# Retention by pairs of heads: 512-column value and swish projections, chunks of 1024 words, loops written out

**Trace summary.** How to read it: one execution, slowest core, us unless ns; L and a number is a source line. 1 busy time by engine, 2 the same in 40 slices (tenths; PEclk the granted TensorE clock), 3 DMA queues, 4 the chain that set the end, 5 groups by cost and what they waited for, 6 DMA issues and landing times.

```text
span 796.4 us, 11616 instructions
## 1 busy us (share of the span) xinstructions
PE 589.8 (74%) x4469; PEld 421.5 (53%) x4469; DVE 250.7 (31%) x437; ACT 198.5 (25%) x296; POOL 13.3 (2%) x28
## 2 busy tenths in 40 slices
PE   3999999999999999977491491491591590690695
PEld 3999999999999999773140140140140230230231
DVE  6675675866664455573001001001001000000001
ACT  5454544466554443230010000010000000000002
POOL 3000000000000000010000000000000000000000
PEclk9999999999999999979596696596696695795699
DMA  8749568355586555889999999999999999999995
GB/s 237 224 137 282 148 194 236 83 170 158 158 238 199 185 176 193 339 357 394 424 429 429 424 427 430 424 430 427 427 427 429 426 427 429 424 430 426 427 417 208
DMA packets 94200, 255.85 MB, mean 321 GB/s; under 512 B 8800, under 2 KB 70240, under 8 KB 81888
## 3 DMA queue, kind: packets, MB, share of 16 engines
q1 hardware_dynamic: 91952, 255.35, 83.5%
q10 hardware_dynamic: 2224, 0.17, 0.2%
HBM read 254.45 MB, written 1.05 MB: 321 GB/s over the span
## 4 chain that ended last, share of the span: by engine, by line
PE 66%; DMA 29%; DVE 2%; ACT 1%; issue 1%; SPq 1%; POOLq 0%; POOL 0%; DVEq 0%; ACTq 0%
PE ps L1092 65%; DMA ring<-in_w_down 28%; DMA gain<-in_g_mix 1%; ACT work L608 1%; DVE hn L751 1%; SPq L484 0%; DVE work L932 0%; PE ps L1171 0%; PE ps L1195 0%; DVE hT L759 0%; DVE split L727 0%; DVE hn L1070 0%; ACT hn L667 0%; SPq L356 0%; DVE work L1009 0%
## 5 line engine op out<-in xcount | busy, mean ns | idle before, releaser
L1092 PE MATMUL ps<-store,work 128*32 128x512 f32 x128 | 73.0, 732 | 174.6 <-DMA ring<-in_w_down 173.9
L1092 PE MATMUL ps<-ring,work 128*32 128x512 f32 x896 | 185.8, 613 | 1.6 <-DVE work L1009 0.9
L727 DVE TENSOR_TENSOR split<-ring,split 128x768 fp32r<-128x768 f32 (+2 forms) x132 | 120.8, 932 | 93.0 <-ACT split L560 92.6
L1092 PE MATMUL ps<-hT,split 128*128 128x256 f32 x1152 | 142.9, 286 | 1.8 <-DVE hT L759 1.8
L1092 PEld LDWEIGHTS ps<-hT,split 128*128 128x128 f32 x1152 | 141.3, 195 | 2.9 <-issue 2.3
L560 ACT ACTIVATE split<-ring 128x768 fp32r<-128x768 f32 (+2 forms) x132 | 107.2, 824 | 120.6 <-PE ps L1092 97.5
L1092 PEld LDWEIGHTS ps<-store,work 128*32 128x32 f32 x128 | 15.7, 130 | 224.0 <-DMA ring<-in_w_down 163.3
L1092 PE MATMUL ps<-split,hT 128*128 128x256 f32 (+2 forms) x672 | 106.5, 316 | 0.0
L1092 PEld LDWEIGHTS ps<-split,hT 128*128 128x128 f32 x672 | 98.1, 190 | 4.4 <-issue 0.5
L1009 DVE COPY work<-ps 128x512 f32<-128x512 f32 x8 | 5.5, 692 | 255.6 <-PE ps L1092 255.6
L1092 PE MATMUL ps<-hT_slot,work 128*32 128x512 f32 x128 | 73.0, 732 | 0.0
(11 more groups left out here) (181 smaller groups left out, 479.2 us busy)
## 6 DMA issues: line engine op xcount, KB each, us to landing
ring<-in_w_up SPq DMA_DIRECT2D x24, 2048.0 KB, 34.6
ring<-in_w_gate SPq DMA_DIRECT2D x18, 2048.0 KB, 25.0
ring<-in_w_in SPq DMA_DIRECT2D x96, 192.0 KB, 4.1
mid<-in_w_up SPq DMA_DIRECT2D x8, 2048.0 KB, 34.2
oRT_slot<-in_w_down SPq DMA_DIRECT2D x7, 2048.0 KB, 26.2
store<-in_w_down SPq DMA_DIRECT2D x7, 2048.0 KB, 17.3
hT_slot<-in_w_down SPq DMA_DIRECT2D x7, 2048.0 KB, 21.7
ring<-in_w_in SPq DMA_DIRECT2D x96, 128.0 KB, 2.4
```

What stands on the lines that cost most here:

```text
L727: dve.tensor_tensor(split[:, s, 1, 0:n], raw(s, n), split[:, s, 0, 0:n].bitcast(F32), ALU.subtract).then_inc(lo_ready, 1)
L1092: return pe.matmul(o, lhsT=l, rhs=r, start=start, stop=stop, skip_group_check=shared)
```

**Timings so far.**

- median of 3 executions: 797.5 us (797.45 to 798.38)
- profiled execution: 798.17 us, span 796.4 us
- busy over the span: PE 74%, PEld 53%, DVE 31%, ACT 25%, POOL 2%
- mean granted TensorE clock: 0.874
- HBM traffic: 321 GB/s over the span
- 180 to 240 us (retention): PE busy 60.00 of 60.00 us, DVE 38.91, ACT 34.31, DMA share 0.58 and 0.81, clock 1.00
- 360 to 380 us (experts): PE busy 15.05 of 20.00 us, DMA share 0.97, 394 GB/s, clock 0.94

**Task.**

```python
yr = retention_chunkwise(qr.reshape(B, S, RET_HEADS, RET_KEY_DIM),     # 4 heads, key 128
                         kr.reshape(B, S, RET_HEADS, RET_KEY_DIM),
                         vr.reshape(B, S, RET_HEADS, RET_VALUE_DIM))   # value 256
mu = jnp.mean(yr, axis=-1, keepdims=True)
var = jnp.mean(jnp.square(yr - mu), axis=-1, keepdims=True)
yr = ((yr - mu) * lax.rsqrt(var + EPS)).reshape(B, S, RET_V_WIDTH)
o_ret = (jax.nn.silu(gr_swish.astype(jnp.float32)) * yr).astype(x.dtype)

merged = (jax.nn.sigmoid(gate_a) * (o_attn @ w_attn_branch[layer])
          + jax.nn.sigmoid(gate_r) * (o_ret @ w_ret_branch[layer]))
x = x + merged @ w_out[layer]
```

**Modification.** Retention works on two heads at a time. Value and swish quads have 512 weight columns for each of the two token tiles, and all three quads have chunks of 1024 words. The loops over heads, one on each of the five engines, are written out for two pairs. Each pair's scores, products, norm, swish and turn are of double size; the turn of zeros is gone, and PSUM banks are given out anew.

```diff
@@
         resid_f = take(T)
         dist = take(T)
         take = carve([0])
-        qkR = take(2 * T).rearrange("p (a t) -> p a t", a=2)
-        vR = take(TT * RV).rearrange("p (a n) -> p a n", a=TT)
-        attR = take(3 * P)
-        swish = take(TT * RV).rearrange("p (a n) -> p a n", a=TT)
+        qkR = take(4 * T).rearrange("p (a t) -> p a t", a=4)
+        attR = [take(3 * P) for _j in range(2)]
+        vR, swish = (mid[:, a:a + TT * 2 * RV].rearrange("p (a n) -> p a n", a=TT) for a in (0, TT * 2 * RV))
         take = carve([3072])
-        oR = take(TT * RV).rearrange("p (a n) -> p a n", a=TT)
+        oR = take(TT * 2 * RV).rearrange("p (a n) -> p a n", a=TT)
         take = carve([0])
         merged = take(KT * T).rearrange("p (k t) -> p k t", k=KT)
         mtmp = take(2 * T).rearrange("p (k t) -> p k t", k=2)
@@
 
         GI = D // 256
         Q_RET = 3 * PAIRS
-        Q_GATE = Q_RET + 3 * RET_HEADS
+        TWOS = RET_HEADS // 2
+        Q_GATE = Q_RET + 3 * TWOS
         Q_ATTN = Q_GATE + GI
         Q_WRET = Q_ATTN + PAIRS // CH
         Q_OUT = Q_WRET + 2 * RET_HEADS // CH
         QUADS = Q_OUT + KT // CH
-        W_A, W_R, W_G, W_B = 2 * NG * P, 2 * RV, 2 * 512, D
+        W_A, W_R, W_G, W_B = 2 * NG * P, 4 * RV, 2 * 512, D
 
         def raw(s, n):
             return ring[:, 0, s * RAW:s * RAW + n]
@@
             with sp.Fori(1, PAIRS) as i:
                 load_pair(i)
 
-            with sp.Fori(0, RET_HEADS) as i:
-                load_quad(Q_RET + 3 * i, columns_of(qk_v, 2, RK, i))
-                load_quad(Q_RET + 1 + 3 * i, plain_columns(COL_RV, RV, i))
-                load_quad(Q_RET + 2 + 3 * i, plain_columns(COL_RG, RV, i))
+            for i in range(TWOS):
+                load_quad(Q_RET + 3 * i, columns_of(qk_v, 2, 2 * RK, i))
+                load_quad(Q_RET + 1 + 3 * i, plain_columns(COL_RV, 2 * RV, i))
+                load_quad(Q_RET + 2 + 3 * i, plain_columns(COL_RG, 2 * RV, i))
 
             sp.sem_inc(gate_loaded, 64)
             with sp.Fori(0, GI) as i:
@@
             link(pool.memset(ident_b[:, :], 0.0))
             pool.affine_select(out=ident_b[:, :], in_=ident_b[:, :], compare_op=ALU.not_equal, fill=1.0, base=0,
                                pattern=[[-1, NP]], channel_multiplier=1).then_inc(const_ready, 1)
-            with pool.Fori(0, RET_HEADS) as i:
-
+            for i in range(TWOS):
                 pool.wait_ge(rvar, i + 1)
-                pool.tensor_tensor(out=rstdR[:, :], in0=meanvar[:, :, 1], in1=half_neg[:, 0:TT],
+                pool.tensor_tensor(out=rstdR[:, :], in0=meanvar[:, :, 1], in1=half_neg[:, :],
                                    op=ALU.pow).then_inc(rrstd, 1)
             inv_root(1)
             inv_root(2)
@@
                 attention(i, W_A)
             attention(PAIRS - 1, W_R)
 
-            def retention(i, n_next):
+            def turned_high(i):
+                act.wait_ge(roT_done, i + 1)
+                act.activation(oRT[:, 0, 4 * i:4 * i + 4, :].rearrange("p a t -> p (a t)"), banks(4),
+                               ACT.Copy).then_inc(roT_hi, 1)
+
+            for i in range(TWOS):
                 for s in range(CH):
                     high(Q_RET + 1 + 3 * i, s, W_R)
                 act.wait_ge(chunk_used, CH * (Q_RET + 1 + 3 * i))
-                act.activation(qkR.rearrange("p a t -> p (a t)"), bank(0), ACT.Copy).then_inc(rqk_ev, 1)
-
-                act.wait_ge(roT_done, i + 1)
-                act.activation(oRT[:, 0, bass.ds(2 * i, 2), :].rearrange("p a t -> p (a t)"), bank(5),
-                               ACT.Copy).then_inc(roT_hi, 1)
+                act.activation(qkR.rearrange("p a t -> p (a t)"), banks(0), ACT.Copy).then_inc(rqk_ev, 1)
+                if i > 0:
+                    turned_high(i - 1)
                 for s in range(CH):
                     high(Q_RET + 2 + 3 * i, s, W_R)
                 act.wait_ge(chunk_used, CH * (Q_RET + 2 + 3 * i))
-                act.activation(vR.rearrange("p a t -> p (a t)"), bank(1), ACT.Copy).then_inc(rv_ev, 1)
+                act.activation(vR.rearrange("p a t -> p (a t)"), banks(2), ACT.Copy).then_inc(rv_ev, 1)
                 for s in range(CH):
                     if s == CH - 1:
                         act.wait_ge(chunk_used, CH * (Q_RET + 3 + 3 * i))
-                        act.activation(swish.rearrange("p a t -> p (a t)"), bank(2), ACT.Silu).then_inc(r_swish, 1)
-                    high(Q_RET + 3 + 3 * i, s, n_next)
-
-            with act.Fori(0, RET_HEADS - 1) as i:
-                retention(i, W_R)
-            retention(RET_HEADS - 1, W_G)
+                        act.activation(swish.rearrange("p a t -> p (a t)"), banks(6), ACT.Silu).then_inc(r_swish, 1)
+                    high(Q_RET + 3 + 3 * i, s, W_R if i < TWOS - 1 else W_G)
 
 
             for q in range(GI):
@@
                     act.activation(dst[:, 2 * q:2 * q + 2, :].rearrange("p c t -> p (c t)"), bank(2 * (q % 2) + a),
                                    ACT.Sigmoid).then_inc(g_ready, 1)
                 if q == 0:
-
-                    act.wait_ge(roT_done, RET_HEADS + 1)
-                    act.activation(oRT[:, 0, 0:2, :].rearrange("p a t -> p (a t)"), bank(5), ACT.Copy).then_inc(roT_hi, 1)
+                    turned_high(TWOS - 1)
             for Q in (Q_WRET, Q_WRET + 1, Q_OUT):
                 for s in range(CH):
                     high(Q, s, W_B)
@@
                 dve.memset(qT[(1 - j) * HEAD_DIM:(2 - j) * HEAD_DIM, j], 0.0).then_inc(zeros_ready, 1)
 
             dve.sem_inc(aoT_lo, 1)
-            dve.sem_inc(roT_lo, 1)
 
             mean_square(0)
             dve.wait_ge(s_gain, 16)
@@
             dve.wait_ge(s_gk, 16)
             dve.tensor_tensor(wr[:, :, :], wr[:, :, :], gain_k[:, :].unsqueeze(2).to_broadcast([P, KT, NR]),
                               ALU.mult).then_inc(wr_ready, 1)
-            dve.memset(oR, 0.0).then_inc(r_out, 1)
             dve.wait_ge(decay_done, RET_HEADS)
 
-            def retention(i, n_next):
+            def turned_low(i):
+                dve.wait_ge(roT_hi, i + 1)
+                tiles = slice(4 * i, 4 * i + 4)
+                dve.tensor_tensor(oRT[:, 1, tiles, :].rearrange("p a t -> p (a t)"), banks(4),
+                                  oRT[:, 0, tiles, :].bitcast(F32).rearrange("p a t -> p (a t)"),
+                                  ALU.subtract).then_inc(roT_lo, 1)
+
+            for i in range(TWOS):
+                n_next = W_R if i < TWOS - 1 else W_G
                 for s in range(CH):
                     low(Q_RET + 1 + 3 * i, s, W_R)
-                dve.wait_ge(roT_hi, i + 1)
-                dve.tensor_tensor(oRT[:, 1, bass.ds(2 * i, 2), :].rearrange("p a t -> p (a t)"), bank(5),
-                                  oRT[:, 0, bass.ds(2 * i, 2), :].bitcast(F32).rearrange("p a t -> p (a t)"),
-                                  ALU.subtract).then_inc(roT_lo, 1)
+                if i > 0:
+                    turned_low(i - 1)
                 for s in range(CH):
                     low(Q_RET + 2 + 3 * i, s, W_R)
-                dve.wait_ge(rat_done, i + 1)
-                for c, n in ((0, T), (T, P)):
-                    ins = dve.scalar_tensor_tensor(attR[:, c:c + n], ps[:, 3, c:c + n], float(RK) ** -0.5,
-                                                   decay[:, bass.ds(i, 1), 0:n].rearrange("p a n -> p (a n)"),
-                                                   ALU.mult, ALU.mult)
-                ins.then_inc(rat_ev, 1)
+                for j in range(2):
+                    dve.wait_ge(rat_done, 2 * i + j + 1)
+                    for c, n in ((0, T), (T, P)):
+                        ins = dve.scalar_tensor_tensor(attR[j][:, c:c + n], ps[:, j, c:c + n], float(RK) ** -0.5,
+                                                       decay[:, 2 * i + j, 0:n], ALU.mult, ALU.mult)
+                    ins.then_inc(rat_ev, 1)
                 for s in range(2):
                     low(Q_RET + 3 + 3 * i, s, n_next)
 
-                dve.wait_ge(ry_done, i + 1)
-                for t in range(TT):
-                    dve.bn_stats(stats[:, t, :], ps[:, 4, t * RV:(t + 1) * RV]).then_inc(r_stats, 1)
-
-                dve.wait_ge(r_stats, TT * i + TT)
-                dve.tensor_copy(gap[:, :], half_neg[:, :]).then_inc(r_gap, 1)
-                for t in range(TT):
-                    dve.bn_aggr(meanvar[:, t, :], stats[:, t, :]).then_inc(r_aggr, 1)
-                dve.wait_ge(r_aggr, TT * i + TT)
+                for j in range(2):
+                    dve.wait_ge(ry_done, 2 * i + j + 1)
+                    for t in range(TT):
+                        dve.bn_stats(stats[:, TT * j + t, :], ps[:, 2 + j, t * RV:(t + 1) * RV]).then_inc(r_stats, 1)
+
+                dve.wait_ge(r_stats, 2 * TT * (i + 1))
+                dve.tensor_copy(gap[:, :], half_neg[:, 0:2]).then_inc(r_gap, 1)
+                for m in range(2 * TT):
```

(73 more changed lines are left out.)

**Effect.** The kernel needs nearly the same time, 0.25% less.

The changed kernel takes 795.59 us (median of 22 executions) against 797.57 us, a ratio of 0.9975 (95% interval 0.9968 to 0.9983): 2.0 us less, with 1.4 to 2.6 us in the interval. The forecast was 5.3 us. The profiled execution took 797.63 us, its span 795.9 us against 796.4.

The account below looks back on a forecast made before the run. TensorE's own work was taken to bound the kernel where the change acts: 5.1 us from value and swish plus 0.6 from transposes less 0.4 of new wait gave 5.3 us, 797.5 to 792.2 us, range 790.0 to 795.6.

Parts of the forecast that it names:

- the price of the old matmuls: Value and swish projections before: 384 matmuls of 256 columns, priced at 49.3 us or 128 ns each.
- the term for value and swish: Retention projections: 384 matmuls at 49.3 us become 192 of 512 columns at 44.2 us, 5.1 us less.
- The price of the new form, 230 ns: Per 512-column matmul, from the output projection's 96 in 22.1 us; 192 would take 44.2 us.
- Twenty transposes became sixteen: Retention transposes, with the dummy turn of zeros dropped: 3.0 us becomes 2.4, 0.6 us less.
- Scores and products were taken as unchanged: Retention on TensorE: query/key projections, scores and products keep their columns, so no term in the sum.
- a new wait of 0.4 us: First retention chunk, split by VectorE after the last attention copies: up to 0.5 us new wait, 0.4 in the sum.
- TensorE alone is on the chain of waits: From 140 to 250 us the chain was taken as almost nothing but TensorE's matmuls.
- The chunks of 1024 words come in time: Chunk supply: ScalarE 1.06 us and VectorE 1.23 us against 2.8 us of TensorE, so both keep ahead.
- doubled evictions, norm and table loads: Rival: they hold up next quad's chunks 3.5 us per pair, 7 us in all, giving 799.2 us; slower 0.04.
- The written-out loops: Loops over heads: three loop turns go, which the chain shows as free, so no gain counted.
- The experts move forward as a whole: Expert stage: first loads are released by their chunks, so the memory-bound tail moves forward as a whole.

**Why the prediction was wrong, and where it was right.**

The change halves the number of value and swish matmuls (384 of 256 columns become 192 of 512) and handles two heads at a time. The forecast was 5.3 us less, 792.2 us, in a range of 790.0 to 795.6; measured was 795.59 us, 2.0 us less (1.4 to 2.6): faster as forecast and at the very end of the range, but by well under half of the forecast gain.

**The main cause of the gain of 2.0 us** is what a matmul costs beyond its columns, and that is small. With the changed kernel's 512-column matmuls cut into halves, and all else left, value and swish took 46.67 us in place of 44.40: 2.27 us for 192 matmuls, 11.8 ns each, and the whole kernel was as slow as before (ratio 1.0005, 0.9995 to 1.0014). The columns themselves have to be streamed in any case: inside a run a matmul of 256 columns took 120 ns from start to start and one of 512 took 227 to 229, so that the 256 more columns cost 108 ns, or 0.42 ns each, and about 12 ns are left. The smaller part of the gain goes with the four dropped transposes, 0.44 us at 109 ns each; they were not put back by themselves, but the kernel with halved matmuls, which lacks them too, kept 0.37 us in the stage (92.54 against 92.91 us).

**The step that failed is the price of the old matmuls: "49.3 us or 128 ns each".** This divides the busy time of a group by its count, as the text beside the profile before recommends. It holds for one long run and not for many short ones, for two reasons. The busy time includes, for each unbroken run, the tail of its last matmul, some 0.16 us in which the next run is already at work. Before, there were three such runs per head, twelve in all, or 1.9 us; without the tails the 384 matmuls took 47.38 us, 123.4 ns each. And each of these runs followed scores, products or transposes, whose last matmul hands over early while the second matmul of the projection waits for it: 0.08 to 0.19 us each, 1.4 us in all, which is work that belongs to the run before. That leaves 46.0 us, 120 ns each. So the term for value and swish was 5.1 us where it measured 2.98 from start to start, of which the width is worth 2.27; that is 2.1 of the 2.6 us by which the stage fell short of the forecast. The price of the new form, 230 ns, was a good one, since the row it came from was a single run of 96: 192 were forecast at 44.2 us and took 44.40. The tail is visible beforehand: 48 matmuls listed with 5.99 us were followed by the next run 5.83 us after their start. The long latency (286 ns for a matmul that costs 120) is what hangs over.

The Trainium skill, "TensorE: Matmul & The Clock Gate", section "Single matmul latency", gives (398 + N)/2.4 ns at the full clock for one bf16 matmul of N columns. By it, as an estimate, the latency is 273 ns for 256 columns and 379 for 512. The rows of these traces have 286 and 392 for rounded float32, near it. The page's distinction of this latency from the gap between matmuls is the one that was missed.

**Smaller terms.** Twenty transposes became sixteen, forecast at 0.6 us by the same division of busy time (150 ns each); from start to start it is 1.77 to 1.59 us, 0.18, and 0.44 with the handovers put back. Scores and products were taken as unchanged; from start to start they took 0.51 us more in all. That is no work: inside the runs their spacing is the same (215 ns for a product of 256 columns), but each run's last matmul hands over after 28 to 31 ns, and half as many runs have half as many such short ends; the value and swish row is shorter by the same amount. Against the gain, a new wait of 0.4 us was forecast at the handover from attention, for the first larger chunk (put at "up to 0.5" before it entered the sum). There is none: the last attention products start 2.11 us ahead of the first query/key matmul in both traces. The place was rightly named as tight: the chunk was ready 1.2 us before TensorE came for it in the kernel before and 0.6 us in the changed one. The sum of the stage is thus 2.98 + 0.18 - 0.51 = 2.65 us.

**What was right.** TensorE alone is on the chain of waits from 155 to 338 us. The chunks of 1024 words come in time: ScalarE needs 1.06 us and VectorE 1.23 us for one, and after the swish of a pair, where doubled evictions, norm and table loads were feared to cost 3.5 us a pair, the chunk was ready 4.6 us before TensorE came for it. The written-out loops bring nothing visible: query/key and the first gate quad take 34.66 and 34.65 us. And what is gained in the stage passes on undiminished to the end of the projections: the 671 matmuls behind it take 92.31 and 92.30 us. The experts move forward as a whole: from their first matmul to the end it is 436.2 to 436.7 us with and without the change.

**From 2.66 to 2.0 us.** Behind the projections lies a stretch that varies on its own. From the second norm's transposes to the first expert matmul five traces with and without the change took 17.4 to 18.7 us and one 20.1, and that goes with the time for which the clock stood at 1.2 GHz there (6.8 us in the shortest, 10.2 in four, 13.6 in the longest). The first trace of the changed kernel was the longest one and also started the retention 0.77 us late; a second one of the same kernel took 18.67 us and started 0.60 us early. So the span of that first profile, 0.5 us less than before, is the stage's 2.66 us less 0.77 and less 1.63, with 0.2 us back in the rest. Whether an earlier arrival costs clock on average was tried with 24 filler matmuls in the wait before the gathers: the kernel before with them had a ratio of 1.0001 (0.9991 to 1.0011), the changed one 0.9976 (0.9964 to 0.9988). They brought nothing clear of the noise, and in one of the two traces the gathers still ran mostly at the low clock, so this doesn't settle it. Stage by stage the change is worth 2.66 us, just outside the interval of the timing (1.4 to 2.6). Whether the 0.7 us between that and the measured 2.0 are chance or a small systematic give-back stays open.

**What to carry to other kernels.**

To price a change in the shape or number of matmuls, take the distance from the start of a run of like matmuls to the start of the next, not busy time over count: the second counts a latency tail for each run, and it errs most for the form that is cut into many short runs, which is the form such a change removes. Best is the spacing of starts inside a run, since two runs of different kinds share their edge. Wider moving operands save only the part that isn't columns, here 11.8 ns per matmul saved at 2.4 GHz, or about 5% of a stream of 256-column matmuls. When a gain of some microseconds is judged by one profile, cut both spans into the same pieces first, since here the start of the stage and the routing, where the clock fell, each moved by 1.4 us between two executions of the same kernel.

**What the runs showed that was not expected.**

- A projection matmul on rounded float32 (float32r) with its weight load took 120 ns from start to start inside a run for 256 columns, 174 ns for 384 (twelve of the attention's in 2.09 us) and 227 to 229 ns for 512, all at a granted clock of 1.00. Each 128 columns more add 54 ns, 0.42 ns a column, and what is left is about 12 ns at every width. The Trainium skill, "TensorE: Matmul & The Clock Gate", section "Back-to-back issue gap", gives N/2.4 + 2.5 ns for an isolated gap and says that in a stream of weight loads and matmuls the spacing is set by both. By the formula, as an estimate, 192 fewer matmuls would save 0.5 us; the measured 2.27 us decides.
- Where a run of plain float32 matmuls gives way to a float32r projection, the next matmul starts 28 to 31 ns after the last one, and the one behind it 200 to 307 ns later where 120 is usual for 256 columns; the two together take what they would inside their runs. It costs nothing and shifts up to 0.19 us from one group's account to the other's.
- Twenty-four filler matmuls of 128 columns in the wait ahead of the gathers did not fix their clock: 5.84 us for the gathers in one kernel, 3.84 in the other, without a gain clear of the noise in either.
